# Waits placed in TensorE's program ahead of each layer's work, and the constants' load issued ahead of x

### What is the reference?

```python
for l in range(DEPTH):                       # DEPTH = 2
    mod = silu(c) @ ada_w[l] + ada_b[l]
    sh1, sc1, g1, sh2, sc2, g2 = split(mod, 6)
    h = rms_norm(x, norm_mix[l]) * (1 + sc1) + sh1
    x = x + g1 * (hybrid_mixer, mlstm_mixer)[l](h)
    h = rms_norm(x, norm_ffn[l]) * (1 + sc2) + sh2
    x = x + g2 * hier_moe(h)
# one block of 32 tokens in hier_moe, w_gate and w_up 1024x512, w_down 512x1024:
(silu(xb @ w_gate[e]) * (xb @ w_up[e])) @ w_down[e]
```

### What does the change do?

A list `LOOP_PAD` gives a number of waits for each layer. TensorE's program has 358 waits on `cact_ready` reaching 1 at its start, and 168 more ahead of layer 1's work; that semaphore is raised once, when the conditioning vector's activation is written, and stays at 1. The two multiplications of constants ahead of piece 1 of layer 0, with their wait for the constants, are left out; those ahead of pieces 2 and 3 stay. ScalarE's queue issues the load of the constants ahead of the two loads of x instead of behind them.

```diff
+LOOP_PAD = (358, 168)
...
                 for j in js:
-                    if (layer, j) in ((0, 1), (0, 2), (0, 3)):
+                    if (layer, j) in ((0, 2), (0, 3)):
 
                         pe.wait_ge(const_in, 16)
                         for _ in range(2):
...
+            def pad_program(l):
+
+                for _ in range(LOOP_PAD[l]):
+                    pe.wait_ge(cact_ready, 1)
+
+            pad_program(0)
             pe.wait_ge(cact_ready, 1)
             mod_pieces(0, range(3), True, False)
...
                 if l:
+                    pad_program(l)
                     pe.wait_ge(x_ready, 2 * NT * l)
...
             act.dma_start(cact, c).then_inc(c_in, 16)
+            act.dma_start(cst[:, :], consts).then_inc(const_in, 16)
             for t in range(NT):
                 act.dma_start(xs[:, t, :], x[0, t * P:(t + 1) * P, :]).then_inc(x_in, 16)
-            act.dma_start(cst[:, :], consts).then_inc(const_in, 16)
```

### Where does the old version spend its time?

The page is one execution under the profiler, slowest core; times in us unless marked ns, Lnnn a source line. Parts: engine busy times, 40 slices in busy tenths (PEclk is TensorE's granted clock), DMA queues, the critical chain, the costliest instruction groups (busy, mean ns, idle before and its releaser), DMA issues.

```text
span 1499.6 us, 26452 instructions
## 1 busy us (share of the span) xinstructions
PE 1070.8 (71%) x10627; PEld 646.0 (43%) x10628; DVE 364.9 (24%) x1152; ACT 256.6 (17%) x614; POOL 4.8 (0%) x12
## 2 busy tenths in 40 slices
PE   3899996555766565565576899988897665765664
PEld 0477443333544333333344756455654333433332
DVE  0067342111112111111122204252232212212122
ACT  1120321110212101101111313232221101111110
POOL 0000000000000000000000000000000000000000
PEclk9999998777787877777789799998999889899887
DMA  9955788897594987897879643454779999999996
GB/s 390 416 225 205 300 347 354 330 418 325 208 403 182 418 343 318 360 371 318 330 326 384 251 162 113 168 224 169 306 297 427 429 429 428 428 429 429 427 429 272
DMA packets 34916, 490.66 MB, mean 327 GB/s; under 512 B 4097, under 2 KB 4285, under 8 KB 5221
## 3 DMA queue, kind: packets, MB, share of 16 engines
q1 hardware_dynamic: 33840, 486.39, 78.5%
q10 hardware_dynamic: 612, 1.58, 0.3%
q0 software_dynamic: 336, 0.71, 0.1%
HBM read 487.61 MB, written 1.05 MB: 326 GB/s over the span
## 4 chain that ended last, share of the span: by engine, by line
PE 52%; DMA 23%; issue 16%; DVE 5%; ACT 3%; ACTq 0%; SPq 0%; DVEq 0%
DMA ring<-in_moe_gu 21%; PE bank L804 18%; PE bank L825 6%; PE bankacc L558 4%; PE bank L779 3%; PE bankacc L570 3%; PE bank L558 3%; PE bank L533 3%; PE bankacc L481 2%; PE bank L789 2%; DMA cst<-in_consts 2%; PE bankacc L796 1%; ACT RA L951 1%; PE bankacc L533 1%; PE bank L570 1%
## 5 line engine op out<-in xcount | busy, mean ns | idle before, releaser
L804 PE MATMUL bank<-ring,hTb 128*32 128x256 f32 x4096 | 330.6, 476 | 306.3 <-issue 219.1
L804 PEld LDWEIGHTS bank<-ring,hTb 128*32 128x32 f32 x4096 | 161.5, 134 | 448.4 <-issue 306.2
L1494 DVE TENSOR_TENSOR RA<-RA,bank 128x128 f32<-128x128 f32 x71 | 27.2, 383 | 654.3 <-ACT RA L1091 654.3
L825 PE MATMUL bank<-ring,RA 128*32 128x256 f32 x2272 | 140.4, 388 | 26.0 <-DMA ring<-in_moe_w_down 20.0
L1091 ACT ACTIVATE RA<-bank 128x128 f32<-128x128 f32 x71 | 19.7, 278 | 601.0 <-PE bank L804 601.0
L825 PEld LDWEIGHTS bank<-ring,RA 128*32 128x32 f32 x2272 | 74.4, 111 | 79.3 <-DMA ring<-in_moe_w_down 26.1
L796 PE MATMUL bankacc<-RB,RA 32*128 32x256 f32 x1168 | 87.0, 411 | 3.1 <-DVE RA L1509 3.1
L779 PE MATMUL bank<-hTb,hbuf 128*128 128x96 f32 x704 | 85.5, 281 | 4.4 <-DVE hTb L1452 4.4
L779 PEld LDWEIGHTS bank<-hTb,hbuf 128*128 128x128 f32 x704 | 81.9, 195 | 12.3 <-issue 6.8
L1506 DVE SCALAR_TENSOR_TENSOR RA<-RB,small 128x256 f32<-128x256 f32 x71 | 34.4, 485 | 200.4 <-PE bank L825 200.4
L951 ACT ACTIVATE hTb<-bank,modc 128x96 f32<-128x96 f32 (+1 forms) x200 | 68.3, 444 | 83.1 <-PE bank L779 76.1
(11 more groups left out here) (289 smaller groups left out, 816.4 us busy)
## 6 DMA issues: line engine op xcount, KB each, us to landing
ring<-in_moe_gu SPq DMA_DIRECT2D x128, 2048.0 KB, 11.5
ring<-in_moe_w_down SPq DMA_DIRECT2D x64, 2048.0 KB, 13.8
ring<-in_ada_w SPq DMA_DIRECT2D x24, 2048.0 KB, 11.8
ring<-in_in_w SPq DMA_DIRECT2D x11, 2048.0 KB, 14.4
ring<-in_out_w SPq DMA_DIRECT2D x4, 2048.0 KB, 8.1
xs<-in_x ACTq DMA_DIRECT2D x2, 512.0 KB, 17.1
out_x<-xs SPq DMA_DIRECT2D x2, 512.0 KB, 2.6
ring<-in_in_hy_tail SPq DMA_DIRECT2D x1, 800.0 KB, 36.6
```

What stands on the lines that cost most here:

```text
L804: last = mm(bank[5][32 * j:32 * j + 32, 0:2 * P], tokens[:, KC // 2 * i + k, :], w[i][:, :, k, P * j:P * j + P], start=(i + k == 0), stop= ...
L825: last = mm(bank[6][32 * j:32 * j + 32, 0:256], HID[:, f, :], w[2][:, f, 256 * j:256 * j + 256], start=(f == 0), stop=(f == FC - 1))
```

### How fast was the old version?

| what | value |
|---|---|
| time, median of 3 | 1507.88 us (1507.22 to 1509.28) |
| profiled execution, its own time | 1502.09 us |
| span of that execution in the profile | 1499.6 us |
| granted TensorE clock, mean | 0.869 of full speed |
| TensorE matmul busy | 1070.8 us (71%) |
| VectorE / ScalarE busy | 364.9 us (24%) / 256.6 us (17%) |
| weight queue | 33840 packets, 486.39 MB |
| instruction queue q8 | 115 packets, 1.88 MB |
| chain that ended last | PE 52%, DMA 23%, issue 16%, DVE 5%, ACT 3% |

### Faster or slower?

The edit saved 9.2% of the run time.

The changed kernel takes 1367.7 us (median of 4 runs, 1367.43 to 1368.66), against 1507.55 us for the kernel before in the same session: a ratio of 0.9081, 95% interval 0.9053 to 0.9108, or about 140 us less. The profiled execution has a span of 1365.8 us where the one before had 1499.6, and a granted clock of 0.898 where it was 0.869.

The account below looks back on a forecast made before the run. Layer 0's expert loop, bound by reloading its code, should become bound by weights: 434 plus 15 plus 8 makes 457 us, 137 less. With no net change elsewhere, 1508 less 137 is 1371, rounded to 1370 us; range 1352 to 1396 us.

Parts of the forecast that it names:

- TensorE waits for its own program in layer 0: Layer 0's expert loop: 48 instruction transfers in 317 us, TensorE standing 11.12 and 6.28 us before blocks with "issue".
- The loop touches one block more than the buffer keeps: Layer 0's expert loop touches one 16 KB block more than the instruction buffer keeps, so every turn reloads all.
- Layer 1 keeps its place, as the paddings come to nearly two blocks: Layer 1's expert loop: two paddings less the removed instructions come to nearly two whole blocks, so its place stays.
- 180.7 MB at 416 GB/s, 434 us, then 15 us for the cold turn and 8 for the last expert; 137 us less: Layer 0's experts, then bound by their weights, should take 457 us instead of 593.9, so 137 us less.
- the cold turn: First turn of layer 0's expert loop, expected to add about 15 us to the 434 us of weight transfer.
- The start and the second padding come to no net change: Start between 5 us less and 10 us more; layer 1's 168 waits hidden under the residual update.
- The emptied ring does not starve layer 1's projections: Layer 1's projections use a weight slot more slowly than it loads, so the emptied ring should not starve them.

### Why was the prediction right?

The main cause: in the kernel before, TensorE fetched the code of layer 0's expert loop anew in every turn, because the loop (6.6 blocks of 16 KB) lay across eight blocks; moved onto seven it stays in the instruction buffer. Layer 0's experts went from 589.3 to 442.2 us, which is more than the whole difference of the spans (133.8 us). It was shown both ways. With the paddings left out and the rest of the change kept, the kernel took 1497.1 us, ratio 0.9946 (0.9912 to 0.9979), with 57 instruction transfers between 280 and 640 us where the changed kernel had none. The other half of the change, the constants, is therefore not the cause. With other paddings that put layer 0's loop at the very end of its seven blocks, and layer 1's where layer 0's had lain, layer 0 had none either, layer 1 had 70 between 1020 and 1440 us in place of 6 without padding, and the time was 1479.6 us (one run).

The granted clock moved with the fetching. That of layer 0's loop was 0.80 before and 0.88 after, and TensorE was busy there for 362 us before and 326 us after with the same matmuls. It went with the reloading in either layer: in the run just told layer 0's loop, which was kept, had 0.89, and layer 1's, which was reloaded, 0.79. How the 147 us divide between standing for code and slower matmuls was not tried.

Point by point:

- *TensorE waits for its own program in layer 0.* Right. Waits put down to "issue" ahead of the gate and up matmuls fell, and waits for weights came in their place. The waits of TensorE in layer 0's loop, first before (236 to 820 us), then after (236 to 680 us), as total us, times, longest:

```profile
PE bank L804 <- issue: 201.7, 42, 11.3
```

```profile
PE bank L805 <- DMA ring<-in_moe_gu: 58.4, 28, 3.0
PE bank L805 <- issue: 31.5, 19, 6.5
```

- *The loop touches one block more than the buffer keeps.* Right for layer 0, with a qualification that the prediction did not have: a loop that ran only 24 instructions into its eighth block was reloaded in one turn (layer 1) or two (layer 0), not in all; at 38 and at 46 instructions it was reloaded in every turn. These places are counted in the compiled program. The runs themselves show the order: with the loop starting at 54, 76 or 112 of its first block there was no reload, at 139 there were one or two, at 153 and 161 one in every turn. Between 112 and 139, where the count puts the step from seven blocks to eight (behind 114), no run lies. What sets this edge stays open. The Trainium skill, page "Runtime: NRT & Kernel Launch", section "Instruction fetch mechanics", says that TensorE's instruction memory is 128 KiB and is refilled in blocks of 16 KiB. The packets of this case agree with the block (1.88 MB in 115). By that figure of the Trainium skill the memory would hold eight blocks, and here a loop on eight was reloaded; that one block must stay free for the next fetch would fit, but no run shows it. The same section of the Trainium skill also calls this memory only two cache lines of 16 KiB and says that a taken branch to a target outside the current two pages forces a fetch. The runs here do not agree with that, and they decide: between 280 and 640 us the changed kernel's loop branched back over seven blocks eight times with no instruction transfer.
- *Layer 1 keeps its place, as the paddings come to nearly two blocks.* The outcome was right, the count was wrong: two written waits make one instruction, so the paddings less the removed instructions are 255 instructions, one block less one instruction.
- *180.7 MB at 416 GB/s, 434 us, then 15 us for the cold turn and 8 for the last expert; 137 us less.* The term that was mis-sized is the cold turn, the first one, in which the code is fetched. TensorE stood in it as expected (3.93 and 4.72 us before two of the experts), but nine slots lay loaded ahead, and the weight queue, which sets the time, hardly noticed: from 233.2 to 280 us it moved 18.7 MB where 428 GB/s would have made 20.0, a loss of about 3 us and not 15. The 434 us were nearly right by luck, as two errors offset each other. The rate was 428 GB/s (280 to 640 us) and not 416; the kernel before had 429 in layer 1 as well between 1130 and 1460 us, and the stretch with 416 ran on past the end of its loads. The weights were more than 180.7 MB: the last slot of layer 0 landed at about 667 us, and 184.3 MB moved from 233.2 us until then, an estimated 431 us at 428 GB/s. From there to the last scatter took 8.5 us, as forecast. 431, 3 and 8 make the 442 us that were measured, where the forecast had 457 (for a stretch some 5 us longer), and the loop gained 147 us.
- *The start and the second padding come to no net change.* Close: 0.7 and 2.4 us. No row had priced a wait, so that it came out so near is partly luck. Loading the constants first and dropping two multiplications brought the first expert matmul from 232.5 to 230.2 us (the run without padding); the 358 waits put it to 233.2. Ahead of the first matmul they took 19.43 us (9.35 to 28.78 us in the chain), but x landed only at 27.6 us, so most of that was hidden. Ahead of layer 1's first matmul, where the second padding stands, 2.4 us more passed than before.
- *The emptied ring does not starve layer 1's projections.* Right: 683.7 to 845 us shows no wait for weights, and the ten us lost up to layer 1's first gather are the 2.4 us of the padding and a stretch at a granted clock of 0.66 where it was 0.93. The prediction had no term for it; why the clock was lower there was not tried. The 3.0 us behind the gather are within what executions of the same kernel differ by.

So the mechanism was as forecast, and that 1370 us met 1367.7 so closely was partly luck: the loop gained 10 us more than the sum said, and 13 us that the sum had at zero were lost outside it.

### What carries over to other kernels?

Where an engine with a hardware loop stands for several microseconds with "issue" as the reason and nothing else to blame, count the packets of the instruction queue in one turn. If they are as many as the blocks of the loop, the code is being fetched anew: shorten the loop, or move it so that it touches one block fewer. Find the block borders from the trace (the stalls inside a turn) and not from a count of the source alone: here two written waits made one instruction, and a count that took the labels of the compiled program as instructions put the loop on seven blocks where it lay on eight; stay a margin away from the edge, as any edit ahead of the loop moves it. Before taking the padding's cost for given, see what the engine would have waited for in its place.

### What did the runs show of the hardware?

- TensorE kept a loop of 1678 instructions (107 KB, by the count of the compiled program) when it lay on seven blocks of 16 KB, wherever it began in the first: at 76 and at 112 (layer 0) there was no instruction transfer between 280 and 640 us, and at 54 (layer 1 of the changed kernel) none between 940 and 1310 us. When it ended 38 or 46 instructions into an eighth block, it was fetched again in every turn, 48 transfers in 317 us or about eight a turn.
- In layer 0's loop of the kernel before and of the kernel without padding, TensorE stood 4.4 to 5.5 us where its code ran out inside an expert, 5.9 to 6.4 us where it ran out ahead of a turn's third expert (kernel before), and 10.5 to 11.5 us at the head of most turns. That two missing blocks meet there, one behind the branch back and one behind the jump over the unused code, is a reading that no run tested.
- A wait that is met at once took 54 ns as written (19.43 us for 358), or 109 ns an instruction, as two were packed in one. With 430 and with 484 waits at the start the first matmul came at 33.14 and 35.81 us in place of 28.78, 7.03 us or 56 ns a wait for the 126 more.
- A turn of layer 0's loop went from 54 to 44 us when the code was kept, and there the transfer of nine slots (18.9 MB at 428 GB/s) was the whole of it.
